# Bias rows added on GpSimd and top-256 selection by rounds of eight, in a two-layer transformer block on one core

## The chip, the cores and the metric

The kernel runs on one core of one Trainium2 chip. A core has TensorE (PE), which multiplies matrices into PSUM, VectorE (DVE), ScalarE (ACT), GpSimd (POOL) and SyncE (SP), which here only issues transfers. The engines run side by side and meet through semaphores. The metric is the device time of one execution in microseconds, the median of several.

## The reference, cut to what matters

The program is a hybrid layer (differential attention, gated delta rule, expert-choice feed-forward) followed by a second layer with a state-space branch and a sparse attention branch. Two pieces matter here. All tensors are float32, with 1024 tokens and 1024 channels.

The modulation rows. Six rows of 1024 are computed from a vector; the last four (gt1, sh2, sc2, gt2) are used after the first layer's mixing:

```python
sh1, sc1, gt1, sh2, sc2, gt2 = jnp.split((jax.nn.silu(c) @ w_mod + b_mod)[:, None, :], 6, axis=-1)
...
x_new = x + gt1 * (jnp.concatenate([o_da, o_gdn], axis=-1) @ w_out)
x_new = x_new + gt2 * expert_choice_ffn(modulate(x_new, norm2_g, sh2, sc2), w_router, w_gate, w_up, w_down)
# modulate(x, g, shift, scale) = rms_norm(x, g) * (1.0 + scale) + shift
```

The sparse attention. Each query scores all earlier keys with a small index network and attends (8 heads) only to its 256 best keys, ties taken in the order of their positions, as a top-k does. Queries are taken in 8 blocks of 128. The first two blocks see at most 256 keys, so nothing is selected there; blocks 2 to 7 see 384 to 1024.

## The kernel before, in words

The kernel is a list of stages run one after the other. A stage is one block of code with a part for each engine, and all engines wait for each other at its end; within a stage each engine runs its part in the written order, so that order and the semaphores alone set what happens when. All tiles lie in one SBUF tensor, `arena`, and one PSUM tensor, `psum`, so the profile names every tile by these two.

Three stages are touched.

`stage_da_project` projects queries, keys and values on TensorE. Beside that, VectorE builds the four modulation rows in 8 pieces of 512, adds the bias piece `b` (and 1.0 for the third row) as it takes each from PSUM, and SyncE stores them to a scratch row in DRAM (`row_out`, lines 396 to 407).

`stage_gdn_out` ends the gated delta rule: it normalises and gates that branch's output into `catB`. Its SyncE part also asks for what the next stage needs, in the order of lines 1441 to 1449: the gate, a gain, the output weight `w_o` (4096 KB), the four rows broadcast to all 128 partitions (2048 KB), the norm's gain `g2` (512 KB, broadcast) and the router's weights `w_r`. GpSimd has no work in it.

`stage_out_router` multiplies `catA` and `catB` by `w_o` in 8 tiles of 128 tokens (line 1577), adds the input, normalises, modulates and computes the router's logits. TensorE waits for `w_o` at its start. GpSimd first multiplies the third row by `g2` (line 1541), then issues stores. VectorE waits for the rows before its first tile and for that product before its first modulation.

`stage_sparse` is the sparse attention. TensorE takes 64 heads (`turns`: blocks 0, 1, then 7, 6, 5, 4, 3, 2, with 8 heads each). For one head n it transposes the probabilities, computes the logits of head n + 2 (line 2797), does half of one projection for gates (4 products of 512 columns, line 2809, up to head 51) and multiplies by the values (line 2831). VectorE (`attend`, line 2948) adds the block's bias to the logits and takes their maximum, ScalarE takes the exponential. The bias `B(i)` of a block is 0 at the chosen keys and very negative elsewhere; before its first head, VectorE must have made it out of the index scores, which lie in the same tile. This selection is cut in units that VectorE runs between two heads.

Before the change, two blocks are selected at a time, by a search for the 256th largest score bit by bit: each unit counts for both blocks how many scores reach a candidate (line 2897, a pass over 1024 columns for block 7), then two small instructions change the candidate's bits (lines 2911 and 2913). After 32 bits a last unit (`masked`) counts the scores above the bound, finds the equal ones, ranks them by a running sum and writes the bias (lines 2921 to 2927). A pair is done in 16 heads. The next lines say where the units stand:

```python
while r < min(UNITS * (n + 1) // (2 * HEADS), UNITS * len(pairs)):   # UNITS = 33, HEADS = 8
    choose(r)
    r += 1
```

`finish` closes a block: it waits for the values of its last head and divides by the sums. The helper `Steps` waits after each instruction until it has ended.

The rounds of eight that the change brings stand in the kernel already, in `stage_choose`, where the experts choose tokens: `max` finds the 8 largest of a row (MAX8), `max_index` their places, and `match_replace` overwrites them (MATCH_VALUE_LOAD, which loads the eight values, and MATCH_REPLACE8), over 512 columns on 32 partitions.

## Time and profile before

| what | value |
|---|---|
| median of 3 runs | 3939.54 us (3928.38 to 3942.23) |
| profiled execution | 3939.54 us |
| its span (first to last instruction) | 3937.7 us |
| mean granted TensorE clock | 0.948 |
| busy in the span: PE, DVE, ACT, POOL | 3623.9, 1520.3, 759.4, 368.3 us |
| memory read and written | 380.04 MB and 48.07 MB |

The busy share of PE is an average over eighteen stages. Matmuls are pipelined and their ends are modelled, so a busy PE is not at its peak. The span must be cut into stages to see who waits for whom: `stage_gdn_out` runs from 1129.7 to 1149.7, `stage_out_router` to 1298, and `stage_sparse` from 2466 to 2881. In the rows, a window row gives the stretch, its length, the busy time of PE, of PE's weight loads, of DVE, ACT and POOL (with their instructions in brackets), the granted TensorE clock as a share of 2.4 GHz, the DMA share and GB/s. A timeline row gives the start and duration in us, engine, line and operation, the tiles with their shapes, and in square brackets how long the engine stood idle before it and on whom. A form row gives line, engine, operation, shapes and count, then busy time in us and the mean of one in ns, then idle time before.

### The profile page before, as it was taken

Reading aid. Unit: us, or ns where it says so; the run is one execution under the profiler, and the core shown is the slowest. Engines: PE = TensorE matmul, PEld = TensorE weight load, DVE = VectorE, ACT = ScalarE, POOL = GpSimd, SP = SyncE. Lnnn points to the kernel's source line nnn. Section 1 sums busy time; section 2 is a strip of 40 time slices with the busy share of each in tenths; the row PEclk is TensorE's granted clock in tenths of the full one; section 3 lists DMA queues with packets and bytes.
Section 4 is the critical chain, followed back from the end, with each engine's and each line's share of the span. In section 5 each row is a group of like instructions: output and inputs, shape, how many; then the busy total and the mean of one; then the engine's idle time right before and its main releaser. Section 6 shows DMA issues by size and latency. Waiting matters only on the chain. (4 is left out here: it accounts for less than half of the span.)

```text
span 3937.7 us, 32752 instructions
## 1 busy us (share of the span) xinstructions
PE 3623.9 (92%) x12692; PEld 1910.6 (49%) x12692; DVE 1520.3 (39%) x2703; ACT 759.4 (19%) x1408; POOL 368.3 (9%) x347
## 2 busy tenths in 40 slices
PE   7998999987889499999987999889999899999999
PEld 3445656544765344444433664345544444444444
DVE  3526662576333400001008563978521322222420
ACT  2004451442431000000002223223220111111000
POOL 0000000014620000000001020000000122221000
PEclk8999998988989699999988999889999999999999
DMA  6400000014332598888844032112132111110300
GB/s 241 142 9 23 1 1 14 30 58 120 87 124 96 176 347 311 316 318 322 309 154 186 0 64 83 51 30 75 33 112 96 43 43 43 43 50 30 144 22 32
DMA packets 200718, 431.22 MB, mean 110 GB/s; under 512 B 71561, under 2 KB 125993, under 8 KB 187761
## 3 DMA queue, kind: packets, MB, share of 16 engines
q1 hardware_dynamic: 191154, 397.85, 29.2%
q0 software_dynamic: 8272, 29.38, 2.5%
q8 instruction: 92, 1.51, 0.2%
q10 hardware_dynamic: 1152, 2.10, 0.1%
q14 instruction: 48, 0.39, 0.0%
HBM read 380.04 MB, written 48.07 MB: 109 GB/s over the span
## 5 line engine op out<-in xcount | busy, mean ns | idle before, releaser
L1820 PE MATMUL psum<-arena 128*128 128x512 f32 x1536 | 673.1, 596 | 5.5 <-DMA arena<-in_w_gate_dram 3.1
L3165 PE MATMUL psum<-arena 128*128 128x512 f32 x1232 | 531.5, 594 | 5.7 <-DVE arena L3223 4.1
L1820 PEld LDWEIGHTS psum<-arena 128*128 128x128 f32 x1536 | 290.4, 191 | 365.5 <-issue 362.5
L3165 PEld LDWEIGHTS psum<-arena 128*128 128x128 f32 x1232 | 234.4, 191 | 302.2 <-issue 294.5
L3319 PE MATMUL psum<-arena 128*128 128x512 f32 x528 | 228.6, 595 | 3.6 <-PEq L3138 3.6
L2809 PE MATMUL psum<-arena 128*128 128x512 f32 x416 | 201.7, 629 | 0.1
L742 PE MATMUL psum<-arena 128*128 128x512 f32 (+1 forms) x512 | 198.2, 543 | 1.1 <-PEq L456 1.1
L2897 DVE TENSOR_SCALAR_CACHE_REDUCE arena<-arena 128x1024 f32<-128x1024 f32 (+2 forms) x192 | 173.7, 943 | 1.9
L477 PE MATMUL psum<-arena 64*128 64x512 f32 (+1 forms) x384 | 156.1, 551 | 11.1 <-ACT arena L531 10.2
L3319 PEld LDWEIGHTS psum<-arena 128*128 128x128 f32 x528 | 100.3, 190 | 132.0 <-issue 131.8
L2113 PE MATMUL psum<-arena 128*128 128x512 f32 (+1 forms) x384 | 162.1, 582 | 0.0
L3234 DVE TENSOR_TENSOR arena<-arena,psum 128x512 f32<-128x512 f32 x44 | 30.3, 688 | 305.7 <-PE psum L3165 305.7
L742 PEld LDWEIGHTS psum<-arena 128*128 128x128 f32 x512 | 97.1, 191 | 96.3 <-issue 93.0
L1911 DVE SCALAR_TENSOR_TENSOR arena<-psum,arena 128x1024 f32<-128x1024 f32 x16 | 20.6, 1285 | 309.8 <-PE psum L1820 309.8
L3154 POOL TENSOR_TENSOR arena<-arena 128x512 f32<-128x512 f32 x22 | 28.7, 1304 | 1153.1 <-issue 783.3
L350 PE MATMUL psum<-arena 128*128 128x512 f32 (+1 forms) x320 | 127.8, 555 | 1.9 <-PEq L154 1.9
L2809 PEld LDWEIGHTS psum<-arena 128*128 128x128 f32 x416 | 77.9, 197 | 103.8 <-issue 102.3
L2113 PEld LDWEIGHTS psum<-arena 128*128 128x128 f32 x384 | 88.8, 233 | 68.5 <-issue 55.6
L1577 PE MATMUL psum<-arena 128*128 128x512 f32 x256 | 114.3, 607 | 1.8 <-PEq L1438 1.8
L1897 DVE TENSOR_TENSOR arena<-arena,psum 128x1024 f32<-128x1024 f32 x16 | 19.6, 1223 | 242.5 <-PE psum L1820 242.5
L3008 PE MATMUL psum<-arena 128*128 128x512 f32 x256 | 112.2, 601 | 0.9 <-PEq L2771 0.9
L3071 PE MATMUL psum<-arena 128*128 128x512 f32 x256 | 110.1, 592 | 2.4 <-PEq L2984 2.4
(514 smaller groups left out, 4674.2 us busy)
## 6 DMA issues: line engine op xcount, KB each, us to landing
arena<-in_w_gate_dram SPq DMA_DIRECT2D x32, 2048.0 KB, 7.4
arena<-in_w_up_dram SPq DMA_DIRECT2D x32, 2048.0 KB, 9.1
arena<-in_w_down_dram SPq DMA_DIRECT2D x32, 2048.0 KB, 8.0
arena<-in_w_mod_dram SPq DMA_DIRECT2D x12, 2048.0 KB, 9.5
arena<-gd_rows SPq DMA_DIRECT2D x56, 256.0 KB, 4.3
arena<-in_w_in_dram SPq DMA_DIRECT2D x22, 512.0 KB, 4.3
arena<-in_w_ffn_gate_dram SPq DMA_DIRECT2D x11, 1024.0 KB, 5.4
arena<-in_w_ffn_up_dram SPq DMA_DIRECT2D x11, 1024.0 KB, 5.4
```

The costliest lines, as they stand in the source:

```text
L350: ins = nc.tensor.matmul(e.ps[:, i % 4, 0:n], w[:, c % 2, k, m * P:(m + 1) * P], e.hT[:, k, s:s + n], start=(k == 0), stop=(k == KD - 1))
L477: ins = nc.tensor.matmul(ps[:, 3 * m + j, 0:n], e.qT[64 * m:64 * m + 64, h, t * P:(t + 1) * P], e.kT[64 * m:64 * m + 64, h, c:c + n], star ...
L742: ins = nc.tensor.matmul(e.ps[:, i % 4, 0:n], w[:, (m // 2) % 2, k, (m % 2) * P:(m % 2 + 1) * P], e.hT[:, k, s:s + n], start=(k == 0), sto ...
L1577: ins = nc.tensor.matmul(ps[:, 2 * (t % 2) + j, :], cat(k)[:, t * P:(t + 1) * P], w[:, k, j * 512:(j + 1) * 512], start=(k == 0), stop=(k ...
L1820: ins = nc.tensor.matmul(ps[:, banks + j, :], lhs[:, k], W[n][:, h, k % 4, j * 512:(j + 1) * 512], start=(k == 0), stop=(k == KD - 1))
L2113: ins = nc.tensor.matmul(ps[:, BANK(i), 0:n], lhs, w[:, (c + 2) % 3, k, 0:n], start=(k == 0), stop=(k == KD - 1))
L2809: ins = nc.tensor.matmul(ps[:, 7, :], wg[:, c % 2, k], hT[:, k, n * 512:(n + 1) * 512], start=(k == 0), stop=(k == KD - 1))
L2897: nc.vector.tensor_scalar((rank, equal)[j][:, 0:(i + 1) * P], B(i), bound[:, j:j + 1], 0.0, ALU.is_ge, ALU.add, accum_out=count[:, j:j + 1 ...
L3008: ins = nc.tensor.matmul(ps[:, 2 * (i % 4) + g, :], wp[:, g, k, m * P:(m + 1) * P], y[:, k, n * 512:(n + 1) * 512], start=(k == 0), stop=( ...
L3071: ins = nc.tensor.matmul(ps[:, 2 * (t % 4) + j, :], e.merged[:, k, t * P:(t + 1) * P], w[:, k, j * 512:(j + 1) * 512], start=(k == 0), sto ...
L3165: ins = nc.tensor.matmul(out(q), left[:, k], right[:, k], start=first and k == 0, stop=last and k == 3, skip_group_check=not first)
L3319: ins = nc.tensor.matmul(ps[:, bank + t, :], left(c)[:, tok(t)], right(c), start=first and c == 0, stop=c == KC - 1, skip_group_check=not ...
```

## The change

The addition of the bias (and of 1.0) leaves the projection stage, where only plain copies stay. In `stage_gdn_out` SyncE now also loads the four bias rows, broadcast to all partitions, and the output weight is asked for last. GpSimd gets three instructions there: the sum of rows and bias over 4096 columns, plus 1.0 on the third row, times the gain. The waits for rows and gain in the router go; TensorE's wait for the router's weights moves to its start. In `stage_sparse` each block's 256 best are found in 32 rounds (`rounds = TOPK // 8`): find the 8 largest, overwrite them by a very low number; at the end one instruction turns the overwritten places into 0 and all others into a large negative number. Blocks are taken one by one, and the rounds are spread over the heads by a new rule.

```diff
@@ stage_da_project
-            sp.dma_start(bm.rearrange("p a n -> p (a n)"), e.in_["b_mod"][:, 2 * D:6 * D]).then_inc(s_bm, 16)
...
-                if c // 2 == 2:
-                    nc.vector.scalar_tensor_tensor(out=row[0:1, c % 2], in0=e.ps[0:1, 6 + c % 2, :], scalar=1.0, in1=b, op0=ALU.add, op1=ALU.add).then_inc(s_rev, 1)
-                else:
-                    nc.vector.tensor_tensor(row[0:1, c % 2], e.ps[0:1, 6 + c % 2, :], b, ALU.add).then_inc(s_rev, 1)
+                nc.vector.tensor_copy(row[0:1, c % 2], e.ps[0:1, 6 + c % 2, :]).then_inc(s_rev, 1)
@@ stage_gdn_out
-            sp.dma_start(e.w_o, e.in_["w_out"][0].rearrange("(k p) n -> p k n", p=P)).then_inc(e.s_wo, 16)
             for i in range(2):
                 sp.wait_ge(e.s_rowst[i], 64)
-            sp.dma_start(e.rows, e.rows_dram.partition_broadcast(P)).then_inc(e.s_rows2, 16)
-            sp.dma_start(e.g2, broadcast_rows(e.in_["norm2_g"][0])).then_inc(e.s_g2, 16)
+            sp.dma_start(e.rows, e.rows_dram.partition_broadcast(P)).then_inc(s_rows, 16)
+            sp.dma_start(bm.rearrange("p a n -> p (a n)"), broadcast_rows(e.in_["b_mod"][0, 2 * D:6 * D])).then_inc(s_rows, 16)
+            sp.dma_start(g2, broadcast_rows(e.in_["norm2_g"][0])).then_inc(s_rows, 16)
             sp.dma_start(e.w_r, e.in_["w_router"][0].rearrange("(k p) n -> p k n", p=P)).then_inc(e.s_wr, 16)
+            sp.dma_start(e.w_o, e.in_["w_out"][0].rearrange("(k p) n -> p k n", p=P)).then_inc(e.s_wo, 16)
+
+        @block.gpsimd
+        def _(pool):
+            own = Steps(pool, s_pown)
+            pool.wait_ge(s_rows, 48)
+            own(nc.gpsimd.tensor_tensor(e.rows, e.rows, bm, ALU.add))
+            own(nc.gpsimd.tensor_scalar(e.rows[:, 2], e.rows[:, 2], 1.0, None, ALU.add))
+            own(nc.gpsimd.tensor_tensor(e.rows[:, 2], e.rows[:, 2], g2, ALU.mult))
@@ stage_out_router
-            pool.wait_ge(e.s_rows2, 16)
-            pool.wait_ge(e.s_g2, 16)
-            nc.gpsimd.tensor_tensor(e.rows[:, 2], e.rows[:, 2], e.g2, ALU.mult).then_inc(s_gain, 1)
...
             pe.wait_ge(e.s_wo, 16)
+            pe.wait_ge(s_w, 16)
...
-                if t == 0:
-                    dve.wait_ge(e.s_rows2, 16)
...
-                if t == 0:
-                    dve.wait_ge(s_gain, 1)
@@ stage_sparse
-            def counted(g):
...
-            def masked(g):
...
             def choose(r):
-                g, u = divmod(r, UNITS)
...
+                b = B(chosen[::-1][r // rounds])
+                sel(nc.vector.max(m8, b))
+                sel(nc.vector.match_replace(b, m8, b, REPL))
+                if r % rounds == rounds - 1:
+                    nc.vector.tensor_scalar(b, b, 0.5 * REPL, -BIG, ALU.is_gt, ALU.mult).then_inc(s_bias, 1)
...
             r = 0
+            lead = rounds // 2
             for n, (a, i, h) in enumerate(heads):
                 attend(n)
                 if h == 0 and a >= 1:
                     finish(a - 1)
-                while r < min(UNITS * (n + 1) // (2 * HEADS), UNITS * len(pairs)):
+                if a < len(free):
+                    upto = (rounds + lead) * (n + 1) // (len(free) * HEADS)
+                else:
+                    upto = rounds * (a - len(free) + 1) + lead + rounds * (h + 1) // HEADS
+                while r < min(upto, rounds * len(chosen)):
                     choose(r)
                     r += 1
```

So 48 rounds (block 7 and half of block 6) stand in the first 16 heads, three behind each; then four rounds behind each head, half of them for the next block and half for the one after, until the last are done at head 51.

The order of VectorE's instructions between two of the first heads, before (L2948 and L2950 are the head, L2897 the counts for blocks 7 and 6, L2911 and L2913 the candidate):

```order
L2948 ISA arena<-psum,arena 128x128
L2948 ISA arena 128x1
L2950 TENSOR_SCALAR arena<-arena 128x1
L2897 TENSOR_SCALAR arena<-arena 128x1024
L2897 TENSOR_SCALAR arena<-arena 128x896
L2911 TENSOR_SCALAR arena<-arena 128x2
```

And now (L2897 and L2899 are the head, L2884 the maxima, L2885 the replacement):

```order
L2897 ISA arena 128x1
L2899 TENSOR_SCALAR arena<-arena 128x1
L2884 MAX arena<-arena 128x8
L2885 MATCH_REPLACE arena<-arena 128x1024
L2884 MAX arena<-arena 128x8
L2885 MATCH_REPLACE arena<-arena 128x1024
L2884 MAX arena<-arena 128x8
L2885 MATCH_REPLACE arena<-arena 128x1024
L2897 ISA arena<-psum,arena 128x128
```

Where two units of both blocks stood behind a head, three rounds of block 7 alone stand now.

SyncE's transfers in `stage_gdn_out`, before:

```order
L1441 DMA arena<-gate_scratch 128x4x1024
L1443 DMA arena<-in_gdn_norm_g_dram 128x1
L1444 DMA arena<-in_w_out_dram 128x8x1024
L1447 DMA arena<-mod_rows 128x4096
L1448 DMA arena<-in_norm_g_dram 128x1024
L1449 DMA arena<-in_w_router_dram 128x8x16
```

And now, with GpSimd's part of the same stage behind it:

```order
L1431 DMA arena<-gate_scratch 128x4x1024
L1433 DMA arena<-in_gdn_norm_g_dram 128x1
L1436 DMA arena<-mod_rows 128x4096
L1437 DMA arena<-in_b_mod_dram 128x4096
L1438 DMA arena<-in_norm_g_dram 128x1024
L1439 DMA arena<-in_w_router_dram 128x8x16
L1440 DMA arena<-in_w_out_dram 128x8x1024
```

```order
L1442 UNCONDITIONAL_BRANCH
L1446 TENSOR_TENSOR arena<-arena 128x4096
L1447 ISA
L1447 TENSOR_SCALAR arena<-arena 128x1024
L1448 TENSOR_TENSOR arena<-arena 128x1024
L1428 UNCONDITIONAL_BRANCH
```

The weight moved behind a transfer of 2048 KB that is new and three that stood behind it, and GpSimd's product by the gain moved ahead of the stage's end, with two instructions in front of it.

## Rows read from the trace of the kernel before

**Rows 1.** Windows of the sparse attention: first 16 heads, then up to the stage's end

```profile
2467.00:2580.10 113.10, 87.00 (x240) 41.73 (x240) 108.18 (x260) 18.25 (x57) 0.00 (x0) 0.88 0.16 45
2580.10:2620.00 39.90, 36.39 (x132) 20.15 (x133) 31.98 (x87) 11.65 (x17) 0.00 (x0) 0.84 0.09 27
2620.00:2822.90 202.90, 200.44 (x872) 119.02 (x871) 146.45 (x437) 59.77 (x99) 0.00 (x0) 1.00 0.18 58
2822.90:2881.00 58.10, 54.25 (x257) 32.46 (x256) 14.82 (x55) 22.40 (x53) 0.00 (x0) 0.99 0.04 14
```

**Rows 2.** VectorE's timeline, one early head and the unit behind it

```profile
2473.30 0.29 DVE L2948 CUSTOM_DVE_ANT_0 arena<-psum,arena 128x128 f32<-128x128 f32 x1
...
2473.70 1.27 DVE L2897 TENSOR_SCALAR_CACHE_REDUCE arena<-arena 128x1024 f32<-128x1024 f32 x1
...
2476.48 1.28 DVE L2897 TENSOR_SCALAR_CACHE_REDUCE arena<-arena 128x1024 f32<-128x1024 f32 x1
```

**Rows 3.** VectorE's timeline, masking of the first pair and the head behind it

```profile
2565.13 1.28 DVE L2921 TENSOR_SCALAR_CACHE_REDUCE arena<-arena 128x1024 f32<-128x1024 f32 x1
...
2580.08 1.22 DVE L2948 CUSTOM_DVE_ANT_0 arena<-psum,arena 128x1024 f32<-128x1024 f32 x1
...
2581.41 0.19 DVE L2954 RECIPROCAL arena<-arena 128x8 f32<-128x8 f32 x1
```

**Rows 4.** VectorE's timeline, two heads in a row at 1024 and at 640 columns

```profile
2616.80 1.23 DVE L2948 CUSTOM_DVE_ANT_0 arena<-psum,arena 128x1024 f32<-128x1024 f32 x1 [2.36 <-PE psum L2797]
...
2624.96 1.23 DVE L2948 CUSTOM_DVE_ANT_0 arena<-psum,arena 128x1024 f32<-128x1024 f32 x1 [2.35 <-PE psum L2797]
...
2796.94 0.82 DVE L2948 CUSTOM_DVE_ANT_0 arena<-psum,arena 128x640 f32<-128x640 f32 x1 [1.33 <-PE psum L2797]
...
2803.46 0.83 DVE L2948 CUSTOM_DVE_ANT_0 arena<-psum,arena 128x640 f32<-128x640 f32 x1 [2.18 <-PE psum L2797]
```

**Rows 5.** The window of the router's products

```profile
1150.00:1283.80 133.80, 129.82 (x397) 66.33 (x398) 40.97 (x48) 18.22 (x32) 10.96 (x17) 0.96 0.30 102
```

**Rows 6.** SyncE's timeline, issue of weight and rows

```profile
1130.71 0.43 SPq L1444 DMA_DIRECT2D arena<-in_w_out_dram  x1
1131.23 3.29 SPq L1447 DMA_DIRECT2D arena<-mod_rows  x1
```

**Rows 7.** Transfers around it: KB each, median us from issue to landing

```profile
arena<-in_w_out_dram SPq DMA_DIRECT2D x1, 4096.0 KB, 17.5
...
arena<-mod_rows SPq DMA_DIRECT2D x1, 2048.0 KB, 21.9
```

**Rows 8.** Timeline, the first router product and GpSimd's product by the gain

```profile
1150.01 10.54 PE L1577 MATMUL psum<-arena 128*128 128x512 f32 x17 [1.79 <-PEq L1438]
...
1156.26 2.35 POOL L1541 TENSOR_TENSOR arena<-arena 128x1024 f32<-128x1024 f32 x1 [42.58 <-DMA arena<-in_norm_g_dram]
```

**Rows 9.** Forms of GpSimd's instructions, 512 columns

```profile
L1080 POOL TENSOR_TENSOR arena<-arena 128x512 f32<-128x512 f32 x20 | 25.6, 1286 | 44.1 <-DMA arena<-gd_rows 44.1
```

**Rows 10.** Timeline of VectorE in the expert choice, rounds at 512 columns

```profile
1298.80 0.68 DVE L1705 MAX8 arena<-arena 32x8 f32<-32x512 f32 x1 [0.32 <-PEq L1529]
...
1299.51 0.08 DVE L1707 MATCH_VALUE_LOAD arena<-arena 32x8 f32 x1
...
1300.30 0.08 DVE L1709 MATCH_VALUE_LOAD arena<-arena 32x8 f32 x1
...
1301.08 0.68 DVE L1705 MAX8 arena<-arena 32x8 f32<-32x512 f32 x1
```

**Rows 11.** Forms of VectorE's passes in the sparse attention

```profile
L2897 DVE TENSOR_SCALAR_CACHE_REDUCE arena<-arena 128x1024 f32<-128x1024 f32 x32 | 40.8, 1276 | 0.6
...
L2897 DVE TENSOR_SCALAR_CACHE_REDUCE arena<-arena 128x384 f32<-128x384 f32 x32 | 19.5, 610 | 0.0
...
L2922 DVE TENSOR_SCALAR arena<-arena 128x1024 f32<-128x1024 f32 x1 | 0.8, 755 | 0.0
...
L2922 DVE TENSOR_SCALAR arena<-arena 128x384 f32<-128x384 f32 x1 | 0.4, 423 | 0.0
```

More of the change, by code:

```diff
@@ L1523, in stage_out_router @@
     s_x, s_hst = [e.sem(f"or_xin{i}") for i in range(2)], [e.keep_sem(f"or_hst{i}") for i in range(2)]
[L1524 to L1525 removed]
+    s_mm, s_x1, s_x1a, s_sq, s_var, s_rt, s_own, s_h2, s_tr, s_hT, s_lg, s_mx, s_ex, s_pr, s_at = (
+        e.sem(f"or_{n}") for n in ("mm", "x1", "x1a", "sq", "var", "rt", "own", "h2", "tr", "hT", "lg", "mx", "ex", "pr", "at"))
     s_xst = e.keep_sem("or_xst")
@@ L2746, in stage_sparse @@
     e.bias.update({i: A.take(f"bias{i}", (i + 1) * P) for i in free})
-    B = lambda i: e.bias[i]
-    equal, rank = A.take("equal", L), A.take("rank", L)
-    cand = A.take("cand", 2).bitcast(I32)
-    bound, drop = cand.bitcast(F32), A.take("drop", 2).bitcast(I32)
-    count, room = A.take("count", 2), A.take("room", 2)
+    B, m8 = lambda i: e.bias[i], e.m8
     e.w_proj, e.s_wproj = A.take("w_proj", 2, 4, D, high=True), [e.keep_sem(f"mg_p{i}") for i in range(2)]
@@ L2760, in stage_sparse @@
     KB = 6
+    rounds = TOPK // 8
     turns = free + chosen[::-1]
-    pairs = [chosen[::-1][i:i + 2] for i in range(0, len(chosen), 2)]
     s_own, s_sel, s_bias = (e.sem(f"sp_{n}") for n in ("own", "sel", "bias"))
@@ L2893, in _ @@
                 nc.vector.tensor_copy(B(i)[:, i * P:], e.const("causal")).then_inc(s_bias, 1)
-            def counted(g):
-                for j, i in enumerate(pairs[g]):
-                    nc.vector.tensor_scalar((rank, equal)[j][:, 0:(i + 1) * P], B(i), bound[:, j:j + 1], 0.0, ALU.is_ge, ALU.add, accum_out=count[:, j:j + 1]).then_inc(sel.sem, 1)
-                    sel.n += 1
-                dve.wait_ge(sel.sem, sel.n)
-            def sign(g):
-                sel(nc.vector.memset(bound, 0.0))
-                counted(g)
-                sel(nc.vector.tensor_scalar(cand, count, float(TOPK), -1.0, ALU.is_lt, ALU.mult))
-                sel(nc.vector.tensor_scalar(cand, cand, 1 << 30, None, ALU.bitwise_xor))
@@ L2968, in _ @@
             finish(TL - 1)
-    A.give("hT2", "w_gates", "gate_out", *(f"bias{i}" for i in range(TL)), "m8", "equal", "rank", "cand", "drop", "count", "room", "pr", "pT", "sm", "on", "hd", "rv")
+    A.give("hT2", "w_gates", "gate_out", *(f"bias{i}" for i in range(TL)), "m8", "pr", "pT", "sm", "on", "hd", "rv")
 def stage_merge(e):
```

41 lines of the change are left out of this document (4 added, 37 removed).

## The prediction

> **What bounds the kernel now.** I read the stage windows first, because the change touches three places of one long program. In the stage of sparse attention [rows 1] the reader is to see two regimes. In its first 113.1 us VectorE is busy for 108.18 while the PE column shows 87.00 at a granted clock of 0.88 (a mean of its two levels, 2.4 and 1.2 GHz): the 16 heads of the two unselected query blocks go at VectorE's pace, since VectorE selects keys between two heads. From 2620.0 to 2822.9 it is the other way round: PE 200.44 of 202.9, VectorE 146.45. The last 58.1 us are PE's too. Then I read VectorE's own timeline [rows 2, 3] for what one head costs it, and the distance of two heads where PE paces [rows 4] for what one costs PE: 8.16 us at 1024 columns, 6.52 at 640. At the router [rows 5] PE is busy for 129.82 of 133.8 us, so a delay of its start is not made up there.
>
> **Part 1, the three bias edits in the projection.** Eight VectorE instructions on one partition become plain copies of the same 512 elements, and one 16 KB load goes. PE paces that stage and waits for none of them. I take 0, between -1 and +1 us.
>
> **Part 2, the row work on GpSimd.** Before, the output weight is asked for at 1130.71 and lands 17.5 us later, at 1148.2; the four rows are asked for at 1131.23 and land 21.9 later, at 1153.1 [rows 6, 7]. So 2048 KB take 4.9 us in this queue. The norm's gain comes 3.1 us behind, at 1156.26 [rows 8]; nobody on the path waits for it, and PE starts the router's product at 1150.01 [rows 8], when the stage before has ended. Now the weight goes last. It had taken twice 4.9 us, so the rows' turn comes at 1148.2 - 9.8 = 1138.4; rows land at 1143.3, the bias rows (2048 KB more) at 1148.2, the gain at 1151.3, and the weight 9.8 later, at 1161.1. SyncE's queue stands no transfer back: it takes 3.29 us to issue the rows [rows 6], as much again for the bias, and so asks for the weight near 1140, long before its turn; behind it comes only the router's input, one stage later. GpSimd waits for the first three together and works inside the earlier stage, whose end all engines await. Its add of two tiles takes 1286 ns at 512 elements and 2.35 us at 1024 [rows 8, 9], which is 2.08 ns per element, so 2.35 + 3072 x 0.00208 = 8.7 us at 4096. The product by the gain is the old one, 2.35. The addition of a constant has no row at this shape: it lies between 0 and the 2.35 of the two-tile form; I take the middle, 1.2. Sum 12.3: GpSimd ends at 1163.6, PE starts 0.3 later (the distance from the stage's end to PE's start is of that size), at 1163.9 instead of 1150.0. That is **+14 us**. Bounds: the weight's own landing sets the start at 1161.1 at the earliest (+11); the dearer constant and a slow start at the lower clock make it +17. The waits on the rows and on the gain that VectorE loses in the router cost nothing before, and PE's added wait on the router's weights is met by then. Nothing else is queued on GpSimd behind these three until the router's stores.
>
> **Part 3, the selection.** Per pair of blocks one bit took six VectorE instructions and 2.78 us at 1024 and 896 columns (2473.70 to 2476.48 [rows 2]), 32 times, and 14.95 us to mask the pair (2565.13 to 2580.08 [rows 3]). Now each block takes 32 rounds of MAX8 and MATCH_REPLACE8. Both stand in the expert choice at 512 elements [rows 10]: MAX8 to the next start 0.71 us, loading the eight values and replacing 0.78, so 1.49 per round. No row has another width. A counting pass costs 1276 ns at 1024 and 610 at 384 [rows 11], 1.04 ns per element, and I let both new passes scale like this one: a round is then 2.56 us at 1024, 2.29 at 896, 2.03 at 768, 1.76 at 640, 1.49 at 512, 1.23 at 384. 32 of each are 364 us where the old selection took some 32 x (2.78 + 2.2 + 1.7) + 15 + 12 + 9 = 250 (the two smaller pairs scaled by their columns, an estimate from the same rows). VectorE has more work than before, and where it paces, this is time.
>
> Now the schedule. A head costs VectorE 0.40 us besides selection at 128 columns (2473.30 to 2473.70 [rows 2]) and 1.33 at 1024 (2580.08 to 2581.41 [rows 3]); between them I go by a straight line: 0.54, 0.67, 0.80, 0.93, 1.07, 1.20. Closing a block I put at 0.9 (one pass of 512, 0.7, and a small instruction), the new masking pass at 0.75 and less, like the one-input comparison [rows 11]; with 1.5 for both, less where the block is narrow:
> First 16 heads: 48 rounds, 32 x 2.56 + 16 x 2.29 = 118.6; heads 8 x 0.40 + 8 x 0.54 = 7.5; one mask, one closing 1.6. Together 127.7, before 113.1.
> Block of 1024: 16 x 2.29 + 16 x 2.03 + 8 x 1.33 + 1.5 = 81.3. PE needs 8 x 8.16 = 65.
> Block of 896: 16 x 2.03 + 16 x 1.76 + 8 x 1.20 + 1.5 = 71.7. PE, by a line through its two costs: 8 x 7.6 = 61.
> Block of 768: 62.0 in the same way. PE 8 x 7.1 = 57.
> Block of 640: 16 x 1.49 + 16 x 1.23 + 7.5 + 1.4 = 52.4 (43.5 for the rounds). PE 8 x 6.52 = 52.
> VectorE paces all of them, the last hardly: 267.4 where they took 242.8 (2580.1 to 2822.9 [rows 1]). From there only 16 rounds of 1.23 are left and PE paces as before, 58.1. In the last block the 384-column rounds are cheaper than PE's head, so PE is behind when VectorE wants to close it; before, the masking let it catch up. I add 4 us for that. Sum 127.7 + 267.4 + 58.1 + 4 = 457.2 against 113.1 + 242.8 + 58.1 = 414.0 (2467 to 2881): **+43 us**.
>
> **The sum.** The profiled execution took 3939.54 us (span 3937.7 and 1.8 around it), which is the median of the three runs. 3939.5 + 0 + 14 + 43 = 3996.5, say **3997 us**.
>
> **The rivals.** (a) *The new passes grow less with width.* The nearest one-input row without a count is the comparison, 755 ns at 1024 and 423 at 384 [rows 11], 0.52 ns per element. If MAX8 and MATCH_REPLACE8 kept their 512-element cost and grew so, a round would be 0.53 us cheaper at 1024, 0.40 at 896, 0.27 at 768, 0.13 at 640. The first 16 heads save 23.4, the next blocks 10.7, 6.4 and 2.1, the last loses 2: +43 becomes about +3, the time 3957. For it: those rows exist. Against it: MAX8 at 512 costs 0.68 us, where by a straight line the counting pass would cost 0.74 and the comparison 0.49; it stands with the former. Chance 5%.
> (b) *The other side: the cost goes by instructions and hardly by width.* One bit of a pair is six instructions, two new rounds are six as well; if a round cost 1.49 at any width, the first 16 heads would take 48 x 1.49 + 9 = 81 instead of 113, and the blocks behind would be PE's alone, without the three masking pauses (the first holds PE in the window that shows 36.39 of 39.90 at 0.84). Those blocks need 235 of PE instead of 242.8. Then -32 - 8 + 14, about 3914. By the slope, (b) and (a) lie on one line: 1.04 gives +43, 0.52 gives +3, and the kernel becomes faster only below about 0.3 ns per element. [Rows 11] has nothing so flat. Chance 3%. The Trainium skill ("VectorE: DVE Perf Modes", Rules for kernel authors) says of chained operations to minimise their count, which taken alone would call this an even exchange. The widths in [rows 11] speak against reading it so here: the same instruction more than doubles from 384 to 1024 elements.
> (c) *PE falls to its lower clock and paces after all.* With VectorE the bound, PE waits a little in each head. The window with 36.39 busy of 39.90 had 0.84, the first one 0.88 [rows 1]. If the four blocks went at 0.77 in the mean, PE would need (65 + 61 + 57 + 52) / 0.77 = 305 and not 267: +38, 4034. For it: the dips in the first window. Against: PE's need in these blocks is 80 to 100% of VectorE's pace, above the 77% busy (87.00 of 113.1) of the first 16 heads, where 0.88 was still granted. Chance 7%. The Trainium skill ("TensorE: Matmul & The Clock Gate", HAM oscillation) describes bursts of matmuls with waits between them that send the clock back each time; by that rule every head's pause would count, and the time would be this rival's. In these rows it has happened only in part.
> (d) *The change on GpSimd is hidden* because the engines do not wait for it: 3983, inside my range. It is against the code, which waits after each of the three inside the block. Chance 5%.
>
> **How the numbers follow.** My forecast has 80%. About 0.5% (20 us) is what a measurement of this kernel tells from no change; the three runs shown spread by 14. Faster by more than that: (b), 3%. Within it, 3920 to 3959: (a) and a remainder, 6%. Slower: the rest, 91%. The range leaves out (a), (b) and (c), 15%, and some of my own spread: 3978 (GpSimd +11, selection +28) to 4020 (GpSimd +17, 64 for the selection with clock dips and late closings).
>
> **What would show it.** In the changed profile: MAX8 and MATCH_REPLACE8 at 1024 near 1215 and 1200 ns; VectorE busy for nearly all of the stage up to the heads of 512 columns, its waits for PE's logits mostly gone; the stage some 43 us longer; PE's first router matmul about 14 us later after the stage's begin, released by GpSimd and not by the weight; PE's clock in the blocks of 1024 to 640 columns above 0.85. Wrong: passes of 1024 elements well under 1 us, or a clock near 0.77 in those blocks, or a router that starts as early as before.

## The result, and the profile after

The changed kernel takes 4002.57 us in the median of 4 runs (3993.7 to 4008.63), the kernel before beside it on the same chip 3936.03 (4 runs, 3928.38 to 3942.23). The ratio is 1.0172 with a 95% interval of 1.0155 to 1.019: 66.5 us slower. The profiled execution of the changed kernel took 4008.05 us, its span is 4006.2; before, the span was 3937.7.

The head of the page after: the span, then busy time, share of the span and number of instructions of each engine.

```profile
span 4006.2 us, 32711 instructions
PE 3653.1 (91%) x12692; PEld 1923.7 (48%) x12692; DVE 1638.4 (41%) x2658; ACT 761.6 (19%) x1408; POOL 380.4 (9%) x349
```

VectorE has gained 118 us of work (1520.3 before) and the kernel 68.5 us of span, of which 54 lie in the sparse attention, as shown next. There VectorE has 117 us more, so about half of the new work is hidden beside PE. PE is busy for 29 us more with the same 12692 instructions; that is the lower clock, seen below.

Where the 68.5 us lie, by the first and last instruction of each stage in both traces:
- 4.5 us had gathered before the change's second part begins. 1.8 us arise ahead of the projection and 3.2 in `stage_gdn_project`, neither of which the change touches, and the other stages up to there give back 0.5. `stage_gdn_project` takes 260.3 us in eight of the twelve kernels' traces and 263.5 in four, two of which have the code of before up to the sparse attention.
- The router ends 13.6 us later, counted from the begin of the stage before it.
- The experts' stages give back about 3.
- The sparse attention lasts 469.5 us (2481.1 to 2950.6) instead of 415.5 (2466.0 to 2881.5): 54 us more.

**The sparse attention.** Windows of the changed kernel: the first 16 heads, the blocks of 1024, 896 and 768 columns together, the block of 640, the rest of the stage. The columns are length, busy time of PE, weight loads, VectorE, ScalarE and GpSimd, then the granted clock of PE, the DMA share and GB/s.

```profile
2482.00:2610.70 128.70, 98.72 (x238) 46.24 (x238) 124.80 (x196) 18.20 (x57) 0.00 (x0) 0.82 0.14 39
2610.70:2828.80 218.10, 200.28 (x792) 115.53 (x791) 209.30 (x370) 57.59 (x87) 0.00 (x0) 0.91 0.15 49
2828.80:2884.70 55.90, 52.82 (x206) 30.17 (x205) 50.45 (x124) 15.17 (x28) 0.00 (x0) 0.94 0.13 38
2884.70:2951.00 66.30, 60.50 (x271) 35.01 (x270) 33.70 (x103) 23.48 (x55) 0.00 (x0) 0.95 0.03 12
```

The reader is to see VectorE busy for 124.80 of 128.70 and for 209.30 of 218.10 us. In [rows 1] the later blocks were PE's (200.44 of 202.9, VectorE 146.45); now VectorE paces all of them down to 768 columns. In the last two windows it is idle again, for 5.5 and 32.6 us.

The forms of the new passes (shapes, number, then busy us and mean ns of one, then idle time ahead of them):

```profile
L2884 DVE MAX8 arena<-arena 128x8 f32<-128x1024 f32 x32 | 39.2, 1224 | 0.7
L2885 DVE MATCH_REPLACE8 arena<-arena 128x1024 f32<-128x1024 f32 x32 | 38.7, 1210 | 0.0
...
L2884 DVE MAX8 arena<-arena 128x8 f32<-128x384 f32 x32 | 17.9, 558 | 0.8
L2885 DVE MATCH_VALUE_LOAD arena<-arena 128x8 f32 x192 | 17.7, 92 | 6.6
L2885 DVE MATCH_REPLACE8 arena<-arena 128x384 f32<-128x384 f32 x32 | 17.4, 545 | 0.0
```

(1224 - 558) / 640 is 1.04 ns per element, the slope of the counting pass in [rows 11]. A round of 1024 columns starts every 2.58 us, one of 384 every 1.24.

What VectorE waits for in this stage (engine, line, what it waited for: us in total, times, longest), before:

```profile
DVE arena L2948 <- PE psum L2797: 65.9, 28, 6.5
DVE arena L2956 <- PE psum L2831: 31.3, 6, 11.8
```

And after:

```profile
DVE arena L2897 <- PE psum L2784: 18.2, 10, 5.1
DVE arena L2905 <- PE psum L2818: 14.9, 6, 6.1
```

The first row of each is the wait for PE's logits, the second the one at the closing of a block. Both shrank, but their meaning turned: where PE paces, a wait of VectorE need not cost anything, and where VectorE paces, it is time. The closing, `finish(a - 1)`, stands behind the first head of the next block in VectorE's order and ahead of that head's selection rounds. VectorE's timeline at the closing of the 640 block (start, length, instruction, and in brackets the idle time ahead of it with its releaser):

```profile
2884.62 0.69 DVE L2897 CUSTOM_DVE_ANT_0 arena<-psum,arena 128x512 f32<-128x512 f32 x1
...
2885.43 0.20 DVE L2903 RECIPROCAL arena<-arena 128x8 f32<-128x8 f32 x1
2891.74 0.69 DVE L2905 TENSOR_TENSOR arena<-psum,arena 128x512 f32<-128x512 f32 x1 [6.12 <-PE psum L2818]
2892.35 0.55 DVE L2884 MAX8 arena<-arena 128x8 f32<-128x384 f32 x1
```

For 6.12 us VectorE stands at L2905, with rounds of 384 columns ready behind it.

**The row work.** SyncE's, GpSimd's and PE's timeline at the router's begin:

```profile
1137.22 13.51 SPq L1440 DMA_DIRECT2D arena<-in_w_out_dram  x1
...
1154.89 8.81 POOL L1446 TENSOR_TENSOR arena<-arena 128x4096 f32<-128x4096 f32 x1 [36.76 <-DMA arena<-in_norm_g_dram]
1163.79 2.79 POOL L1447 TENSOR_SCALAR arena<-arena 128x1024 f32<-128x1024 f32 x1
1166.66 2.34 POOL L1448 TENSOR_TENSOR arena<-arena 128x1024 f32<-128x1024 f32 x1
...
1169.68 5.54 PE L1572 MATMUL psum<-arena 128*128 128x512 f32 x9 [17.46 <-PEq L1428]
```

The weight's transfer (KB, us from issue to landing):

```profile
arena<-in_w_out_dram SPq DMA_DIRECT2D x1, 4096.0 KB, 28.3
```

The window of the router's products, which answers to [rows 5]:

```profile
1169.70:1302.00 132.30, 128.34 (x398) 65.91 (x398) 40.97 (x48) 18.33 (x32) 8.65 (x16) 0.98 0.27 92
```

PE is idle for 17.46 us ahead of the router (1.79 in [rows 8]). The weight lands at 1137.22 + 28.3 = 1165.5 and the last of GpSimd's three ends at 1169.0, so GpSimd sets the begin. The router itself is 1.5 us shorter than in [rows 5] at a clock of 0.98 instead of 0.96.

### The profile page after: what moved, and what is told of

Its sections match the earlier page's. It is cut to its first block and busy times, and to the rows that moved or that the text cites. A ratio compares the mean times of both kernels' runs of the same rounds, so it can differ in the third digit from the quotient of the medians.

```text
span 4006.2 us, 32711 instructions
## 1 busy us (share of the span) xinstructions
PE 3653.1 (91%) x12692; PEld 1923.7 (48%) x12692; DVE 1638.4 (41%) x2658; ACT 761.6 (19%) x1408; POOL 380.4 (9%) x349
## 5 line engine op out<-in xcount | busy, mean ns | idle before, releaser
L1811 PE MATMUL psum<-arena 128*128 128x512 f32 x1536 | 669.2, 594 | 6.2 <-DMA arena<-in_w_gate_dram 3.8
L3119 PE MATMUL psum<-arena 128*128 128x512 f32 x1232 | 532.4, 595 | 5.7 <-DVE arena L3177 4.1
L3273 PE MATMUL psum<-arena 128*128 128x512 f32 x528 | 226.9, 592 | 3.6 <-PEq L3092 3.6
L2796 PE MATMUL psum<-arena 128*128 128x512 f32 x416 | 220.8, 679 | 0.0
L2884 DVE MAX8 arena<-arena 128x8 f32<-128x1024 f32 (+5 forms) x192 | 171.2, 892 | 4.8
L2885 DVE MATCH_REPLACE8 arena<-arena 128x1024 f32<-128x1024 f32 (+5 forms) x192 | 168.5, 878 | 0.0
L1572 PE MATMUL psum<-arena 128*128 128x512 f32 x256 | 112.7, 600 | 17.5 <-PEq L1428 17.5
L2962 PE MATMUL psum<-arena 128*128 128x512 f32 x256 | 111.5, 598 | 0.9 <-PEq L2758 0.9
```

The source lines that it names most:

```text
L1572: ins = nc.tensor.matmul(ps[:, 2 * (t % 2) + j, :], cat(k)[:, t * P:(t + 1) * P], w[:, k, j * 512:(j + 1) * 512], start=(k == 0), stop=(k ...
L1811: ins = nc.tensor.matmul(ps[:, banks + j, :], lhs[:, k], W[n][:, h, k % 4, j * 512:(j + 1) * 512], start=(k == 0), stop=(k == KD - 1))
L2796: ins = nc.tensor.matmul(ps[:, 7, :], wg[:, c % 2, k], hT[:, k, n * 512:(n + 1) * 512], start=(k == 0), stop=(k == KD - 1))
L2884: sel(nc.vector.max(m8, b))
L2885: sel(nc.vector.match_replace(b, m8, b, REPL))
L2962: ins = nc.tensor.matmul(ps[:, 2 * (i % 4) + g, :], wp[:, g, k, m * P:(m + 1) * P], y[:, k, n * 512:(n + 1) * 512], start=(k == 0), stop=( ...
```

## The experiments

Theory A is the prediction's own account: VectorE's passes grow with width and pace the stage, the closings add to it, and GpSimd's work sets the begin of the router. The others are its rivals, above all rival (c), by which PE at its lower clock paces. The stage lengths below are read from each kernel's trace, first to last instruction of the sparse attention; block lengths are the distances between the first heads of two blocks.

### Each part alone

`e1_selection_only` is the kernel before with the changed function of the sparse attention, `e2_rows_only` the changed kernel with the old one.

```diff
# e1_selection_only, against before: only the new stage_sparse
-                while r < min(UNITS * (n + 1) // (2 * HEADS), UNITS * len(pairs)):
+                while r < min(upto, rounds * len(chosen)):
# e2_rows_only, against after: the reverse of this, all else of the change stays
```

> The kernel before with the new selection alone; rows, bias and gain stay as they were. Theory A (VectorE paces the sparse attention, and that stage is lengthened on its own account): the stage takes 469 us as in the changed kernel (414 before), the router starts as early as before, and the time is 54 us above the kernel before, about 3990. Rival B (the two parts feed on each other, for instance the clock or later transfers in the sparse attention depend on the earlier stages): the stage takes another length than 469, by more than 3 us.

Measured: 3989.31 us against 3936.85, ratio 1.0138 (1.0123 to 1.0153), +52.5 us.

```profile
2460.30:2927.00 466.70, 408.75 (x1504) 225.22 (x1504) 418.65 (x793) 114.62 (x227) 0.00 (x0) 0.91 0.13 40
```

The stage is 51.2 us longer than before, and the router starts at 1150.0 as it did. The first 16 heads take 128.9, the blocks behind 81.9, 72.9, 63.2, 54.4 and 42.3. In the changed kernel, with the same code in this stage, the last two are 55.9 and 43.8, and the stage is 2.8 us longer: near the 3 us at which rival B would have won. The 2.8 lie in two closings, whose waits differ by 1.5 and 1.6 us; why is shown with part 3 below. `e4_no_row_work`, once more with this code, has a stage of 469.1 us. So the stage differs by some 3 us between executions of the same code.

> The changed kernel with the old bitwise selection: only the row work moved to GpSimd and the bias edits remain. Theory A (the stage's end waits for GpSimd's three instructions): the router's first product 15 us later after its stage's begin than before, the router ends 13 to 15 us later, time 3950, 14 above before. Rival (the projection's edits or the later weight also act further on): more than 20 above before; or the router makes the late start up: less than 5.

Measured: 3951.53 us, ratio 1.0042 (1.0028 to 1.0057), +14.7 us. GpSimd's and then PE's timeline of this kernel:

```profile
1150.28 8.81 POOL L1446 TENSOR_TENSOR arena<-arena 128x4096 f32<-128x4096 f32 x1 [36.78 <-DMA arena<-in_norm_g_dram]
1159.17 2.79 POOL L1447 TENSOR_SCALAR arena<-arena 128x1024 f32<-128x1024 f32 x1
1162.04 2.34 POOL L1448 TENSOR_TENSOR arena<-arena 128x1024 f32<-128x1024 f32 x1
...
1165.06 3.75 PE L1572 MATMUL psum<-arena 128*128 128x512 f32 x4 [17.48 <-PEq L1428]
```

Here the stages ahead stand on the clock of before, so 1165.06 may be set directly against 1150.01 in [rows 8]: 15.05 us later. The sparse attention lasts 414.7 us in it. The parts add up, 52.5 + 14.7 = 67.2 against 66.5, so neither hides nor feeds the other, as far as times known to some 6 us either way can tell. The bias edits of part 1 are in `e2_rows_only` too: `stage_da_project` takes 215.5 us before and 215.3 in it.

### What sets the router's begin: `e4_no_row_work`

```diff
-            own(nc.gpsimd.tensor_tensor(e.rows, e.rows, bm, ALU.add))
-            own(nc.gpsimd.tensor_scalar(e.rows[:, 2], e.rows[:, 2], 1.0, None, ALU.add))
-            own(nc.gpsimd.tensor_tensor(e.rows[:, 2], e.rows[:, 2], g2, ALU.mult))
```

> The changed kernel without GpSimd's three instructions: GpSimd only waits for the three transfers and the stage ends, so bias, 1.0 and gain are missing from the rows. Theory A (GpSimd's 14 us of work hold the stage's end, and the weight, asked for last, hides behind them): now the weight's landing sets the router's first product, about 10 to 12 us later than in the kernel before instead of 15. Rival D (the work alone is the cost, the new order of transfers is free): the router starts 5 us later or less.

Measured: 4003.99 us in a single run. PE's first router product in the trace:

```profile
1162.38 8.06 PE L1568 MATMUL psum<-arena 128*128 128x512 f32 x14 [13.79 <-DMA arena<-in_w_out_dram]
```

The releaser is now the weight's transfer. On before's clock PE starts 11.6 us late instead of 15.2, so GpSimd costs 3.6 us beyond the landing, and the transfers alone, with the weight last and the 2048 KB of bias rows added, cost the other 11.6. The single time is no lower than that of the changed kernel; a few microseconds can't be judged on one run, and the trace carries this reading, not the time.

### What paces the selection: fewer rounds, and less work for PE

`e7_24_rounds` runs 24 of the 32 rounds of each block, `e5_fewer_gate_products` leaves PE two of eight products in each gate task.

```diff
# e7_24_rounds
-    rounds = TOPK // 8
+    rounds = 3 * TOPK // 32
# e5_fewer_gate_products
-                for k in range(4 * half, 4 * half + 4):
-                    ins = nc.tensor.matmul(ps[:, 7, :], wg[:, c % 2, k], hT[:, k, n * 512:(n + 1) * 512], start=(k == 0), stop=(k == KD - 1))
                 if half == 1:
+                    for k in range(2):
+                        ins = nc.tensor.matmul(ps[:, 7, :], wg[:, c % 2, k], hT[:, k, n * 512:(n + 1) * 512], start=(k == 0), stop=(k == 1))
```

> The changed kernel with 24 rounds per block instead of 32, so it selects 192 keys and leaves the last 64 out: it measures from which cost of a round the new selection stops pacing. Theory A, by the sums of the prediction: first 16 heads 36 rounds, 61.4 + 27.5 + 9.1 = 98 us; the block of 1024 by VectorE 64 and by PE 65, the later ones PE's, 61 + 57 + 52; then 58 to 66; stage 395 to 405 us against 469 with all rounds. Rival (c) of the prediction, PE at a lower clock paces these blocks: the blocks of 1024 to 640 columns hardly shorten, stage above 430.

Measured: 3950.96 us in one run; window of the stage, and VectorE's largest wait in it:

```profile
2480.80:2893.10 412.30, 386.13 (x1504) 215.79 (x1504) 329.74 (x649) 113.67 (x227) 0.00 (x0) 0.95 0.15 45
```

```profile
DVE arena L2905 <- PE psum L2818: 43.8, 7, 10.5
```

The first 16 heads take 98.7 us, as theory A has it, and the stage 57.2 less than in the changed kernel. But it ends at 412.3 and not between 395 and 405: a miss of theory A's number. The four heads that close a block take 15.9, 17.6, 16.8 and 15.2 us where their neighbours take 4.5 to 8. With fewer rounds VectorE runs ahead of PE within a block, and that lead is waited for at the closing; the rounds that VectorE then owes hold the next head back. At the closing itself PE is busy all the time, but not behind it, as the window of the 896 block after its first head shows:

```profile
2661.60:2710.30 48.70, 46.15 (x189) 26.54 (x188) 47.01 (x86) 15.27 (x24) 0.00 (x0) 0.93 0.20 71
```

PE is idle for 2.6 us there and its clock falls below 1. That block takes 64.6 us where 61 were expected, the next two 62.3 and 54.9 for 57 and 52. So a closing costs time even where PE is the one that is late.

> The changed kernel with 2 of the 8 products of each gate task in the sparse attention, so the gates are wrong and PE has some 2.6 us less per head. Theory A (VectorE paces up to the block of 640, the excess over the prediction is the closing of a block, where VectorE waits for PE's backlog): first 16 heads 129 to 131 us and the blocks of 1024, 896 and 768 within 1.5 us of 81.9, 72.9 and 63.2; the heads that close the blocks of 640 and before the last two lose their 3.8 and 6.9 us of extra distance; the stage 10 to 20 us shorter than 469. Rival (c) (PE at its lower clock is what paces): the blocks of 1024 to 768 shorten by 5 us or more each, for PE has a third less to do.

Measured: 3998.32 us in one run, the stage 465.5. Windows of the first 16 heads and of the three blocks behind them:

```profile
2475.70:2604.40 128.70, 65.83 (x139) 32.65 (x140) 124.80 (x196) 18.10 (x57) 0.00 (x0) 0.57 0.14 39
2604.40:2827.80 223.40, 179.32 (x653) 111.09 (x652) 209.29 (x370) 57.38 (x87) 0.00 (x0) 0.68 0.15 47
```

The clock fell to 0.57, near the lower of its two levels, and the first window is 128.70 us long to the digit, with VectorE's 124.80 in it. If PE at a lower clock paced, this kernel would have been far longer there, and with less work for PE at the old clock shorter. It was neither. Behind it the ordinary heads keep their distance to 0.02 us (10.6, 9.4 and 8.2 at the beginning of the three blocks, 9.5, 8.3 and 7.1 at their end), at 0.68 as at 0.91: rival (c) falls as the account of what paces these heads. The three blocks are even 5.3 us longer than the 218.10 of the changed kernel, and the stage only 4.0 shorter where 10 to 20 were expected. That is a miss. The closings stayed (the heads that close the blocks take 12.7, 12.8, 11.8, 10.4 and 8.2 us; only the last lost much of its 12.7): with less work PE went at a lower clock, which is the likely reason, though no run here tells it apart.

### The closings: `e6_close_later`

The only edit moves the closing of a block behind the first two rounds of the next head.

```diff
-                if h == 0 and a >= 1:
-                    finish(a - 1)
+                closed = not (h == 0 and a >= 1)
+                first = r
...
                 while r < min(upto, rounds * len(chosen)):
+                    if not closed and r == first + 2:
+                        finish(a - 1)
+                        closed = True
                     choose(r)
                     r += 1
+                if not closed:
+                    finish(a - 1)
```

> The changed kernel with each block closed after two rounds of the next head instead of before them. Theory A (VectorE waits 14.9 us for PE's values at closings, which the two rounds can fill): that wait falls below 5 us, the stage is 5 to 10 us shorter than 469. Rival E (PE then waits for the closing and gives it back): the wait falls but the stage stays within 3 us.

Measured: 3995.36 us (4 runs) against 3936.81, ratio 1.0147 (1.013 to 1.0164), +58.6 us. Window of the stage and VectorE's wait at the closing:

```profile
2478.10:2937.30 459.20, 404.24 (x1504) 222.73 (x1502) 418.29 (x791) 114.94 (x227) 0.00 (x0) 0.92 0.13 41
```

```profile
DVE arena L2905 <- PE psum L2818: 6.5, 3, 2.5
```

The stage is 10.3 us shorter than in the changed kernel with the same work on VectorE (418.29), and 7.5 shorter than in `e1_selection_only`. The wait falls from 14.9 to 6.5, where less than 5 was expected; 4.5 of the 6.5 stand at the last two closings, where no rounds are left to put ahead, and are the same in the changed kernel. The head that closes the 640 block takes 8.64 us instead of 12.73, the one that closes the 768 block 7.85 instead of 10.78. The passes are the same in length and number, so between 7 and 10 us of the stage are lost to the place of the closings, as theory A has it. The kernel's time agrees, 7.9 us below the 66.5 of the changed kernel, but the two intervals overlap.

### Can the old selection be made faster? `e3_masks_spread` and `e9_ascending`

`e3_masks_spread` is the kernel before with the masking of a pair cut into pieces that are spread over the heads. `e9_ascending` is the kernel before with the blocks in rising order.

```diff
# e3_masks_spread
-            def masked(g):
+            def mask_unit(g, j, part):
...
+            plan = {n: [] for n in range(len(heads))}
+            for g in range(3):
+                span = 15 if g == 0 else 12
+                for u in range(32):
+                    plan[16 * g + u * span // 32].append((search, g, u))
+                for part in range(3):
+                    plan[16 * g + (15 if g == 0 else 13 + part)].append((mask_unit, g, 0, part))
+                    plan[16 * g + 17 + 2 * part].append((mask_unit, g, 1, part))
# e9_ascending
-    turns = free + chosen[::-1]
-    pairs = [chosen[::-1][i:i + 2] for i in range(0, len(chosen), 2)]
+    turns = free + chosen
+    pairs = [chosen[i:i + 2] for i in range(0, len(chosen), 2)]
```

> The kernel before with its bitwise selection kept, but each block's masking cut in three pieces: block 7's at head 15 as before, that of the second block of each pair behind heads of the next turn, and the searches of the later pairs done by the 12th head so that the masks of their first block stand behind heads 13 to 15. Theory A (PE starves in the three masking pauses, everything else of the later blocks is PE's): first 16 heads 7 us shorter, the pauses of 18, 17 and 13 us in the head distances gone, the stage 400 us instead of 414, time 0.3 to 0.5% below before. Rival C (the pauses are only backlog that PE works off, it loses nothing in the second and third): only the first 16 heads gain, 6 us or less, 0.15% at most.

Measured: 3933.17 us (12 runs) against 3936.85, ratio 0.9992 (0.9981 to 1.0002): nothing that can be told from no change. The window of its stage:

```profile
2462.80:2873.90 411.10, 380.44 (x1504) 213.79 (x1504) 302.30 (x838) 113.53 (x227) 0.00 (x0) 0.96 0.15 45
```

The stage is 4.4 us shorter than before, where theory A expected 400: rival C was nearer. The first 16 heads gained 7 us (106.1 for 113.1), but the blocks behind gave 2.6 of them back. PE paces there, busy for 380.44 of the 411.10 us, and VectorE, freed of the masking, waited at the closings instead (38.1 us for 31.3 before).

> The kernel before with its bitwise selection, but blocks and pairs in rising order (2, 3, then 4, 5, then 6, 7). Theory A (the first 16 heads have 69 us of PE work and 113 of VectorE's because the widest pair is selected there; the smallest needs 32 x 1.7 + 9 + 8 = 71): these heads take 71 to 75 us, later turns go at the slower of the two, about 95 and 120 for two blocks each, and with the last two blocks of some 85 the stage takes 370 to 385 instead of 414, time 0.8 to 1.1% below before. Rival F (PE's total work sets the stage and the order only moves the wait): stage above 400.

Measured: 3930.23 us (10 runs), ratio 0.9979 (0.9967 to 0.9992), -6.6 us; the stage lasts 406.8, where theory A expected 370 to 385 and rival F more than 400: a miss for A, which the next run takes up. The first 16 heads fell to 80.5 us. But three heads that mask a pair take 12.5, 17.1 and 21.6 us, and three that close a block 11.9, 10.5 and 12.5, where the neighbours take 4 to 7.6. The load now stands in those six heads.

### Both together: `e10_ascending_spread` and `e11_ascending_spread_close_first`

The old selection in rising order, masks spread, and the closing behind the head's selection work; `e11_ascending_spread_close_first` is the same with the closing ahead of it.

```diff
# e10_ascending_spread, the loop over heads
                 attend(n)
+                for f, *args in plan[n]:
+                    f(*args)
                 if h == 0 and a >= 1:
                     finish(a - 1)
-                while r < min(UNITS * (n + 1) // (2 * HEADS), UNITS * len(pairs)):
-                    choose(r)
-                    r += 1
# e11_ascending_spread_close_first, against e10_ascending_spread
-                for f, *args in plan[n]:
-                    f(*args)
                 if h == 0 and a >= 1:
                     finish(a - 1)
+                for f, *args in plan[n]:
+                    f(*args)
```

> The kernel before with bitwise selection, blocks and pairs in rising order, the masks of the second block of each pair cut in three and put behind heads of the next turn, and each block closed behind the units of the next block's first head. Theory A (what is left in the rising order are the heads of 12, 17 and 22 us where both masks stand and the closings of 12, 10 and 12 us where VectorE waits for PE): the masking heads shorten by the second mask, 4, 6 and 7 us, each closing by 3 to 6; the stage 380 to 390 us, time 0.6 to 0.9% below before. Rival F (PE's total sets the stage, every stop removed is found again elsewhere): the stage stays within 5 us of the 407 of the rising order.

Measured: 3903.79 us (6 runs, 3898.39 to 3917.72) against 3933.62 (11 runs), ratio 0.9926 (0.9909 to 0.9944): 29.8 us faster than the kernel before, and the fastest here.

```profile
2461.70:2848.10 386.40, 372.37 (x1504) 212.31 (x1504) 302.13 (x838) 114.27 (x227) 0.00 (x0) 0.97 0.16 48
```

PE is busy for 372.37 of 386.40 us at 0.97, where [rows 1] had 0.88 in the first window. VectorE's work (302.13) is that of before: the 29 us by which the stage is shorter come from where its passes stand. Rival F, within 5 us of 407, falls.

> The same kernel with each block closed before the units of the next block's first head, as in the kernel before: it splits the gain of the last run. Theory A: the stage 8 to 15 us longer than with the later closing, in the first heads of the blocks. Rival F: the same length within 3 us.

Measured: 3923.08 us in one run. The window of its stage:

```profile
2465.40:2864.90 399.50, 376.82 (x1504) 213.09 (x1504) 302.16 (x838) 114.24 (x227) 0.00 (x0) 0.97 0.15 47
```

It is 13.1 us longer than in `e10_ascending_spread` for two lines that changed places. The three closing heads take 9.6, 16.4 and 16.6 us instead of 4.8, 9.7 and 10.3. This is the experiment with the late closing once more, with the other selection, and it gives the same answer.

## Why the prediction was right, and where it was not

The sign, the two places and the mechanism held. The time lies 5.6 us above the 3997 forecast, in medians, and 11 in the profiled execution. That it is so near is in part luck: the forecast added 57.5 us to 3939.5, and the kernel before has a median of 3936.0, so of the 9.0 us by which the difference was forecast too small, 3.5 are hidden by the base. By its own steps:

**Part 1**, nothing: held (215.3 us for the stage in `e2_rows_only`, 215.5 before).

**Part 2**, +14: PE's first product came 15.05 to 15.2 us late, and the router ended 13.6 to 14.2 late. The order of landings was right: the weight, forecast at 1161.1, landed at 1165.5 on a clock that stood 4.5 later, hence at 1161.0. Three terms were off. The addition of a constant, taken as 1.2, took 2.79 us. My upper bound for it, the 2.35 of the two-tile form, was no bound at all: the one-input instruction is the dearer. The three together took 14.1 us instead of 12.3. PE then started 0.7 us behind GpSimd's end, not 0.3. Against that GpSimd began 1 us earlier than forecast (1150.3 in `e2_rows_only`, forecast 1151.3). And SyncE's issue of the rows took 0.38 us, not 3.29; the long issue, 13.51 us, is the weight's now. So in these two orders the length of an issue did not go with the transfer, but with its place in the queue. This step was wrong and did no harm, since the router's input is asked for only afterwards.

**Part 3**, +43: measured +54.

| stretch | before | forecast | after |
|---|---|---|---|
| first 16 heads | 113.1 | 127.7 | 128.7 |
| block of 1024 | 61.1 | 81.3 | 81.9 |
| block of 896 | 72.9 | 71.7 | 72.9 |
| block of 768 | 48.4 | 62.0 | 63.2 |
| block of 640 | 60.4 | 52.4 | 55.9 |
| rest of the stage | 58.1 | 62.1 | 66.3 |

The rounds were sized well: 2.58 us at 1024 against 2.56, 1.24 at 384 against 1.23. Over the 176 rounds of the paced heads that is some 3 us of the 11.7 by which the stage exceeds the forecast. The step that failed is the 4 us for closings. The five heads that close a block before the last two exceed their ordinary neighbours by 0.8, 1.5, 1.4, 3.8 and 6.9 us, 14.4 together. The sum had 0.9 for each of the first four and the 4, which is 7.6. The mechanism had been named (PE is behind when VectorE wants to close), but for the last block alone, and with a single cause. It begins one block earlier, and the trace shows three causes.

First, VectorE wants the values of a block's last head only one head after its pass over that head's logits. From this pass to the end of the values PE takes 10.1, 11.1 and 13.0 us at the end of the blocks of 896, 768 and 640. VectorE's heads there are 8.34, 7.14 and 5.94 us long and cover less of it each time; the waits are 0.62, 2.97 and 6.12. The shorter heads make 2.4 of the 5.5 us by which the last of these waits exceeds the first; the rest is PE's lateness.

Second, in the last heads of the block of 640, with rounds of 384 columns, VectorE comes every 5.94 us, and PE's last three turns (from the end of one head's values to the end of the next) are 6.52, 6.30 and 6.30, so PE falls 1.3 us behind in them. The prediction had 6.52 from [rows 4] and the rounds of 1.23, but compared only the sums over a block, 52.4 and 52.

Third, and not foreseen at all, one closing makes the next dearer. Behind the closing of the 768 block (it ends at 2832.83) the second head is late by VectorE's wait, ScalarE's exponentials with it, and PE runs dry:

```profile
2834.48 3.70 PE L2796 MATMUL psum<-arena 128*128 128x512 f32 x8
...
2841.53 1.22 PE L2808 MATMUL psum<-arena 128*128 128x128 f32 x5 [2.29 <-ACT arena L2842]
...
2845.11 5.38 PE L2796 MATMUL psum<-arena 128*128 128x512 f32 x8
```

Windows of this turn of PE and of those behind it up to the next closing, then of the same turn in `e1_selection_only`:

```profile
2839.24:2851.55 12.31, 10.02 (x29) 5.48 (x30) 11.76 (x28) 3.15 (x6) 0.00 (x0) 0.72 0.00 1
2851.55:2884.70 33.15, 32.37 (x133) 18.53 (x132) 31.50 (x81) 9.79 (x18) 0.00 (x0) 1.00 0.13 41
2817.05:2827.77 10.72, 8.43 (x29) 4.66 (x30) 10.24 (x25) 3.15 (x6) 0.00 (x0) 0.84 0.00 1
```

After 2.29 us without work PE's granted clock fell, and the turn took 12.31 us instead of the 6.52 at full clock; PE had not made that up when the block closed, though it went at 1.00 again. In `e1_selection_only`, with the same code, PE is idle for the same 2.29 us, but its clock is 0.84: the turn takes 10.72 us, 1.6 less, and the next wait is 4.55 us, again 1.6 less.

`e6_close_later` shows the term itself: with the closing two rounds later the same turn takes 9.54 us, and of the 10.3 us of the stage 7.0 go in the last two closing heads of the five (4.1 and 2.9).

**The rivals.** (a) and (b) fell by the forms: 1.04 ns per element, not 0.52 or nothing. Of chained operations the Trainium skill ("VectorE: DVE Perf Modes", Rules for kernel authors) says to minimise the count. Here there are 45 instructions fewer on VectorE in the stage (793 for 838) and 117 us more of its time (418.69 for 301.93): with passes this wide, their elements decide.
(c) fell with `e5_fewer_gate_products`: at a granted clock of 0.57 the first 16 heads took the same 128.70 us. What is left of it is PE's slow turn behind a closing. The forecast of a clock above 0.85 in the four blocks held (0.91 and 0.94); in the first 16 heads it fell from 0.88 to 0.82. The oscillation that the Trainium skill describes ("TensorE: Matmul & The Clock Gate", HAM oscillation) is seen in these numbers. In the first 16 heads it costs nothing, since VectorE paces there; behind a closing it does cost time: in the turn of 12.31 us PE is busy for 10.02, where 6.52 are enough at full clock.
(d) fell with PE's idle 17.46 us ahead of the router.

**What stays open.** 4.5 us of the profiled execution lie ahead of the first edit that costs anything; `e2_rows_only` has the same code there and does not show them, so they are no part of the change; why `stage_gdn_project` has two lengths stays open. The single runs (`e4_no_row_work`, `e5_fewer_gate_products`, `e7_24_rounds`, `e11_ascending_spread_close_first`) give readings of traces, no prices to the microsecond. How the extra time of a closing splits among its three causes is read from traces and not tested one by one. And no run has the new selection with the blocks in rising order, so what the rounds of eight could do in the order that helped the old selection is not known.

## What to carry to other kernels

When a stage goes from one pacing engine to the other, compare the two engines' pace head by head, and not block by block, and count what a wait sets off: an in-order engine that waits at the end of a block lets the other run dry behind it, and that one comes back at a lower clock and is late for the next closing. Place such a wait behind work that is ready (here two rounds, or the head's selection). In the traces this was worth 7 to 10 us of the stage in one kernel and 13 in another. And before a selection method is replaced, see whether its order is what costs: the old method in another order gained 29.8 us, where the new method in the old order lost 52.5.

## What the runs showed of the hardware

- On GpSimd adding a constant to 128x1024 took 2.79 us, multiplying two tiles of that shape 2.34, and adding two of 128x4096 8.81.
- MAX8 and MATCH_REPLACE8 cost 1.04 ns per element between 384 and 1024 (558 to 1224 ns, 545 to 1210), and MATCH_VALUE_LOAD 92 ns at 128 partitions, where [rows 10] showed 80 at 32.
- With six of eight products of each gate task gone, PE's granted clock in the first 16 heads fell from 0.82 to 0.57, and in the three blocks behind from 0.91 to 0.68. With less work between its waits PE worked more slowly, and the stage was only 4 us shorter.
- After 2.29 us in which PE had no work, its granted clock fell: eight products of 512 columns took 5.38 us, where the eight of the turn before took 3.70.
- SyncE was held for 13.51 us by the issue of a 4096 KB transfer, the seventh in a row, where the same issue took 0.43 us as the third of its stage [rows 6].
